# A decoder trunk on one core: the first panels behind each LayerNorm computed from the un-normalised residual and corrected afterwards

## The chip, the cores and the metric

The kernel runs on one core of one Trainium2 chip. The metric is device time in microseconds (us) of one execution. Before the change three runs took 1478.29, 1480.88 and 1474.98 us, median 1478.29. The names of the engines in the rows: PE is TensorE (PEld its weight loads), DVE is VectorE, ACT is ScalarE, POOL is GpSimd, SP is SyncE.

## The reference

Four layers over 272 tokens (16 meta tokens and 256 of the sequence) of width 1024. A layer is an attention mixer and a gated MLP with a causal convolution of width 3, and each is followed by a LayerNorm over the residual. The mixers are, in order, forgetting attention (fox), sliding-window attention (swa), latent attention (mla) and fox again.

```python
for i in range(DEPTH):
    kind, j = i % N_MIXERS, i // N_MIXERS
    ...
    h = layer_norm(DEEPNORM_ALPHA * h + mix, ln1_g[i], ln1_b[i])
    ffn = conv_glu_ffn(h, ffn_w_in[i], ffn_conv_w[i], ffn_conv_b[i], ffn_w_out[i], valid)
    h = layer_norm(DEEPNORM_ALPHA * h + ffn, ln2_g[i], ln2_b[i])

def layer_norm(x, g, b):
    mu = jnp.mean(xf, axis=-1, keepdims=True)
    var = jnp.mean(jnp.square(xf - mu), axis=-1, keepdims=True)
    return ((xf - mu) * lax.rsqrt(var + LN_EPS) * g + b).astype(x.dtype)
```

## The kernel before

Activations lie transposed: `h` holds the residual as eight chunks of 128 features by 272 tokens. A matrix stage is a list of panels; a panel makes 128 output features for all tokens in one PSUM bank. Float32 precision is kept by splitting: a weight unit of 128 x 1024 (all a panel needs in most stages) lands in `raw`, ScalarE copies it to `w_hi` in a shorter format (`split_hi`, L741), VectorE makes the rest `w_lo = raw - w_hi` (`split_lo`, L1129, shown by the profile as L1125). The activations have such a pair too, `h_hi` and `h_lo`. For each of the eight chunks k PE does three matmuls: hi x hi, lo x hi, hi x lo. A panel is thus 24 matmuls of 272 columns (66 in the down stage, whose panels contract 22 chunks).

Units come from memory through a ring of four slots in program order. Panel j of a stage carries along the split of the unit three panels ahead, on ScalarE and on VectorE, in the place that the panel has in their instruction streams; so the last three panels of a stage split the first three units of the next, and the first three panels of that one split its units 3 to 5. Four PSUM banks go round in most stages (two in `qk`, `q` and `qkv`). The counter `bank_free` rises by one when a panel has been evacuated; panel number p waits until it stands at p - 3, that is, until the panel four before it has left the bank. `panel_done` counts finished panels.

The stages of a layer are v, qk, o, up, down (fox), vk, q, o, up, down (swa), a, qkv, o, up, down (mla). Every o and every down stage ends in a LayerNorm, which I number n = 0 to 7; n even stands behind o, n odd behind down, and n = 7 is the last. What follows n = 0, 2, 4, 6 is an up stage; what follows n = 1, 3, 5 is vk, a and v.

The order on each engine is the order in which the code writes it. Around a LayerNorm it is this:

- PE (`output`, L509): the panels of o or down, then the moments: with a matrix of 1/1024 it sums `total`, `total_sq` and the last chunk over the features (L521 to L527), giving mean and mean square in banks 5 and 6. Then 40 filler matmuls on weights that are there (L534), whose result nobody reads. Then `leading_panels` (L381): the first three panels of the next stage (two in vk) are computed together, chunk by chunk, so that each chunk of `h` is used as soon as VectorE has made it (`h_ready`).
- VectorE (`output`, L1211): for each panel the split of a unit, `h = ALPHA*h - shift` (L1224) and the join `h + panel` (L1230, shown as L1125), which raises `bank_free`. Then it subtracts the mean from chunks 0 to 4 (`CENTER_DVE = 5`), makes the variance after the second, waits for ScalarE's square root, takes the reciprocal (L1247), and per chunk rescales (L1258) and makes `h_lo` (L1252).
- ScalarE: squares of each joined chunk (L827), copy of the mean (L847), square root (L851), `h_hi` (L859).
- POOL (`norm`, L1040): two running additions per chunk, `total` (L1051) and `total_sq` (L1056), then the centring of chunks 5 to 7 (L1061), then beta added to each chunk of `h` (L1065).

In the up stage a panel leaves PSUM through the convolution: ScalarE begins it (L1019, `conv_begun`), VectorE adds two shifted terms (L1488, L1490), and the second of these raises `bank_free`.

## Time and profile before

| | |
|---|---|
| runs | 1474.98 to 1480.88 us, median 1478.29 |
| profiled execution | 1474.03 us, span of its instructions 1472.2 us |
| mean granted TensorE clock | 0.972 |
| busy: PE, DVE, ACT, POOL | 1366.9, 1017.4, 789.1, 447.7 us (93%, 69%, 54%, 30% of the span) |
| bytes moved | 203.38 MB, 138 GB/s in the mean |

How to read the rows further down. A row of the timeline gives start, duration, engine, line, operation, output and inputs, how many such instructions were put together (x40), and in brackets how long the engine was idle before it and which instruction ended that. A row of the groups by line gives shapes, count, busy time, mean duration in ns, and idle time before. A row of the windows gives the stretch, its length, busy time and count for each engine, and then the granted clock (1.00 is full, 2.4 GHz) and the share of the DMA engines.

### The profile page before, as it was taken

How to read it: one execution, taken by the hardware profiler on the slowest of the kernel's cores; microseconds unless marked ns; L12 is line 12 of the kernel's file. 1: busy time of each engine (PE TensorE's matmuls, PEld its weight loads, DVE VectorE, ACT ScalarE, POOL GpSimd, SP SyncE). 2: the span in 40 equal slices, each digit the busy share in tenths (PEclk: the TensorE clock that was granted, in tenths of full speed). 3: DMA queues.
4: the chain of work that ended last, by engine and by line, in shares of the span. 5: the costliest groups of instructions: out<-in, count | busy, mean ns of one | idle time of the engine just before them, and what ended most of it. 6: DMA issues, size and time to landing. Idle time of an engine off the chain costs nothing.

```text
span 1472.2 us, 30684 instructions
## 1 busy us (share of the span) xinstructions
PE 1366.9 (93%) x10501; PEld 1293.0 (88%) x10501; DVE 1017.4 (69%) x2048; ACT 789.1 (54%) x1590; POOL 447.7 (30%) x371
## 2 busy tenths in 40 slices
PE   7899899999898899999986989999997999899996
PEld 6788799999776799999965789999987888799996
DVE  4664877766786787765786767776575665877765
ACT  4554466654455466654444546665444564566643
POOL 2000544423400554333510054433350002644323
PEclk9999999999998999999998999999999999999999
DMA  7231355556321346556340134655633322366562
GB/s 266 90 112 58 115 157 185 172 185 188 121 69 40 115 137 191 171 185 188 114 130 29 58 115 131 188 179 176 192 111 112 114 87 87 106 193 186 186 213 74
DMA packets 56934, 203.38 MB, mean 138 GB/s; under 512 B 6256, under 2 KB 8336, under 8 KB 56720
## 3 DMA queue, kind: packets, MB, share of 16 engines
q1 hardware_dynamic: 56784, 202.20, 43.9%
q8 instruction: 54, 0.88, 0.2%
q14 instruction: 32, 0.26, 0.1%
q0 software_dynamic: 64, 0.03, 0.0%
HBM read 201.13 MB, written 1.05 MB: 137 GB/s over the span
## 4 chain that ended last, share of the span: by engine, by line
PE 78%; DVE 10%; issue 6%; ACT 4%; POOL 1%; DMA 1%; ACTq 0%; SPq 0%; DVEq 0%; POOLq 0%
PE ps L374 21%; PE ps L378 20%; PE ps L377 20%; PE ps L458 3%; PE ps L487 3%; PE ps L394 2%; PE ps L397 2%; PE ps L398 2%; PE ps L505 2%; DVE h L1125 2%; DVE w_lo L1125 2%; ACT probs L791 2%; ACT w_hi L741 1%; DVE rstd L1247 1%; DMA raw<-in_weights 1%
## 5 line engine op out<-in xcount | busy, mean ns | idle before, releaser
L1125 DVE TENSOR_TENSOR w_lo<-raw,w_hi 128x1024 fp32r<-128x1024 f32 x378 | 464.3, 1230 | 235.2 <-ACT w_hi L741 234.0
L374 PE MATMUL ps<-h_hi,w_hi 128*128 128x272 f32 (+1 forms) x1752 | 511.2, 292 | 0.9 <-DVE q_rope L1334 0.9
L377 PE MATMUL ps<-h_lo,w_hi 128*128 128x272 f32 (+1 forms) x1752 | 503.6, 287 | 0.0
L378 PE MATMUL ps<-h_hi,w_lo 128*128 128x272 f32 (+1 forms) x1752 | 503.3, 287 | 0.0
L741 ACT ACTIVATE w_hi<-raw 128x1024 fp32r<-128x1024 f32 x378 | 396.5, 1050 | 159.7 <-PE ps L374 141.4
L374 PEld LDWEIGHTS ps<-h_hi,w_hi 128*128 128x128 f32 x1752 | 331.1, 189 | 3.1 <-DVE q_rope L1334 1.2
L377 PEld LDWEIGHTS ps<-h_lo,w_hi 128*128 128x128 f32 x1752 | 331.3, 189 | 1.0
L378 PEld LDWEIGHTS ps<-h_hi,w_lo 128*128 128x128 f32 x1752 | 331.0, 189 | 0.0
L1099 POOL TENSOR_TENSOR gated<-y 128x272 f32<-128x272 f32 x88 | 133.9, 1522 | 233.7 <-DVE y L1490 233.7
L374 PE MATMUL ps<-hid_hi,w_hi 128*128 128x272 f32 (+2 forms) x644 | 189.9, 295 | 4.4 <-DVE keys L1125 1.6
L377 PE MATMUL ps<-hid_lo,w_hi 128*128 128x272 f32 (+2 forms) x644 | 185.6, 288 | 0.0
L378 PE MATMUL ps<-hid_hi,w_lo 128*128 128x272 f32 (+2 forms) x644 | 185.5, 288 | 0.0
L1051 POOL TENSOR_TENSOR total<-h 128x272 f32<-128x272 f32 x8 | 13.4, 1673 | 461.3 <-DVE h L1125 461.3
L1019 ACT ACTIVATE y<-ps,cst 128x272 f32<-128x272 f32 x176 | 100.4, 570 | 81.1 <-PE ps L378 75.2
L374 PEld LDWEIGHTS ps<-hid_hi,w_hi 128*128 128x128 f32 x644 | 122.3, 190 | 7.1 <-DVE keys L1125 2.4
L377 PEld LDWEIGHTS ps<-hid_lo,w_hi 128*128 128x128 f32 x644 | 122.4, 190 | 0.4
L378 PEld LDWEIGHTS ps<-hid_hi,w_lo 128*128 128x128 f32 x644 | 122.5, 190 | 0.0
L791 ACT ACTIVATE probs<-scores,stats 16x16 f32<-16x16 f32 (+2 forms) x192 | 76.9, 401 | 71.4 <-DVE stats L1191 71.4
L1488 DVE SCALAR_TENSOR_TENSOR y<-ps,cst,y 128x271 f32<-128x271 f32 x176 | 87.3, 496 | 34.7 <-ACT y L1019 31.0
L1490 DVE SCALAR_TENSOR_TENSOR y<-ps,cst,y 128x270 f32<-128x270 f32 x176 | 87.8, 499 | 26.8 <-DVE y L1488 26.8
L374 PE MATMUL ps<-hid,w_hi 128*128 128x272 f32 (+1 forms) x288 | 82.2, 286 | 0.0
L377 PE MATMUL ps<-hid,w_hi 128*128 128x272 f32 (+1 forms) x288 | 82.2, 285 | 0.0
(155 smaller groups left out, 2134.6 us busy)
## 6 DMA issues: line engine op xcount, KB each, us to landing
raw<-in_weights SPq DMA_DIRECT2D x378, 512.0 KB, 3.6
cst<-in_consts SPq DMA_DIRECT2D x1, 1787.5 KB, 11.8
h<-in_x SPq DMA_DIRECT2D x2, 544.0 KB, 5.4
out<-h SPq DMA_DIRECT2D x8, 128.0 KB, 1.8
keys<-y POOLq DMA_DIRECT2D x2, 17.0 KB, 2.2
```

The costliest lines, as they stand in the source:

```text
L374: m = pe.matmul(b, whi, xhi, start=n == 0, stop=False)
L377: pe.matmul(b, whi, xlo, start=False, stop=False)
L378: m = pe.matmul(b, wlo, xhi, start=False, stop=n == len(tiles) - 1)
L458: m = pe.matmul(ps[0:hi - lo, 2 + s, SCOL[ch]:SCOL[ch + 1]], q[:, lo:hi], key[:, 0:hi], start=True, stop=True)
L487: return pe.transpose(b[0:keys_n, col:col + q], pr[0:q, c0:c0 + keys_n], ident[0:q, 0:q])
L741: act.activation(w_hi[slot][:], raw[slot][:], ACT.Copy).then_inc(hi_ready, 1)
L791: ins = act.activation(probs[0:r, hn % 4, PCOL[ch]:PCOL[ch] + hi], scores[0:r, s, SCOL[ch]:SCOL[ch + 1]], ACT.Exp, bias=stats[0:r, s, 1, c ...
L1019: act.activation(y[:, j, :], bank(pu + j), ACT.Identity, scale=col(2), bias=col(3)).then_inc(conv_begun, 1)
L1099: pool.tensor_tensor(gated[:], y[:, 2 * slot, :], y[:, 2 * slot + 1, :], ALU.mult).then_inc(gate_mul, 1)
L1125: return dve.tensor_tensor(out_, a_, b_, op)
L1488: own.link(dve.scalar_tensor_tensor(yj[:, 1:T], b[:, 0:T - 1], col(1), yj[:, 1:T], ALU.mult, ALU.add))
L1490: dve.scalar_tensor_tensor(yj[:, 2:T], b[:, 0:T - 2], col(0), yj[:, 2:T], ALU.mult, ALU.add).then_inc(bank_free, 1)
```

## The change

The normalised activation is rstd * (g*h) - rstd * mean * g + beta. A product with weights W can therefore be made from g*h, before mean and rstd are known, if W*g and W*beta are at hand: out = rstd * W(g*h) - (mean*rstd) * Wg + W*beta. The change does this for the first panels of each stage behind a LayerNorm: three of up, v and a, two of vk (`EARLY`).

- While the panels of o or down are joined, ScalarE writes `x_hi = g*h` for each chunk, and VectorE `x_lo`, its rest (`x_low`). Both have two further columns, g and beta, so a matmul has 274 columns.
- PE computes the early panels one after the other from `x_hi` and `x_lo`, right behind the last panel of o or down. The moment matmuls stand inside the first early panel, ahead of its chunk 6 (`MOMENTS_AT`). The filler matmuls are left out.
- VectorE corrects each early panel (`settle`) into an SBUF buffer (`early_out`), between its rescales, and makes the weight splits that the first panels of the next stage carried along (`split_early`) inside the normalisation too. The next stage's evacuation then reads `early_out` in place of the bank, in its old place in the order, and raises `bank_free` there.
- The two panels behind the early ones are led chunk by chunk from `h_hi` and `h_lo` (`lead=2` in place of 3; none in vk).
- POOL's two additions per chunk become one over `h` and the square together, 544 elements; VectorE centres three chunks and POOL five.

```diff
-CENTER_DVE = 5
+CENTER_DVE = 3
-WARM = 40
+QROW = T + 8
+MOMENTS_AT = 6
+EARLY = {"up": 3, "v": 3, "a": 3, "vk": 2}
...
+        x_parts = sb("x_parts", [P, 2, DC, QROW], F32R)[:, :, :, 0:T + 2]
+        x_hi, x_lo = x_parts[:, 0], x_parts[:, 1]
+        mean_rstd = mean_sq
+        early_out = (squares[:, 0, :], squares[:, 1, :], total)
...
 PE, leading_panels and gemm
-                    for j in range(count):
+                    for j in range(start, start + count):
                         b, slot = bank(p0 + j)[:, t0:T], (u0 + j) % RING
                         if k == 0:
                             if p0 + j >= BANKS:
                                 pe.wait_ge(bank_free, p0 + j - (BANKS - 1))
...
+                        led = isinstance(i, int) and i * s.body + j < early + lead
+                        if not led:
                             panel(s, u0, p0, i, j, rhs, ready, t0)
+                        elif i * s.body + j == early:
+                            leading_panels(s, u0, p0, rhs, ready, early, lead, t0)
...
 PE, output
-                    with pe.Fori(0, WARM // 4):
-                        for _ in range(4):
-                            pe.matmul(ps[:, 7, 0:T], w_hi[slot][:, 0:P], w_hi[slot][:, P:P + T], start=True, stop=True)
+                    def x_chunk(k):
+                        if k == MOMENTS_AT:
+                            moments()
+                        pe.wait_ge(x_ready, DC * n + k + 1)
+
+                    for j in range(EARLY[NEXT[n]]):
+                        panel(s, u1, p1, 0, j, lambda k: (x_hi[:, k, :], x_lo[:, k, :]), x_chunk, t0, T + 2)
...
 ScalarE, square and output
+                act.activation(x_hi[:, k, 0:T], h[:, k, :], ACT.Copy,
+                               scale=ln_par[:, n, 0, k:k + 1]).then_inc(x_hi_done, 1)
...
+                split_early(0)
                 act.wait_ge(mean_done, n + 1)
...
                 for k in range(DC):
+                    if k in (2, 6):
+                        split_early(k // 4 + 1)
...
 POOL, norm
-                    pool.tensor_tensor(total_sq, squares[:, 0, :] if k == 1 else total_sq, squares[:, k % 2, :],
-                                       ALU.add).then_inc(sq_added, 1)
+                    pool.tensor_tensor(totals[:], with_square(0) if k == 1 else totals[:], with_square(k),
+                                       ALU.add).then_inc(sums_added, 1)
...
 VectorE, gemm
+                        if is_early:
+                            dve.wait_ge(settled, before_early + j + 1)
+                        else:
+                            dve.wait_ge(panel_done, i * s.body + (p0 + j + 1))
+                        evac(i, j, early_out[j] if is_early else bank(p0 + j), i * s.body + (p0 + j))
...
 VectorE, output
+                    dve.scalar_tensor_tensor(x_lo[:, k, 0:T], h[:, k, :], ln_par[:, n, 0, k:k + 1],
+                                             x_hi[:, k, 0:T].bitcast(F32), ALU.mult,
+                                             ALU.subtract).then_inc(x_ready, 1)
...
+                    if k == 2:
+                        x_low(0)
+                    if k >= 2:
+                        x_low(k - 1)
...
+                def settle(j):
+                    b, u = ps[:, (p1 + j) % BANKS], early_out[j]
+                    dve.wait_ge(panel_done, p1 + j + 1)
+                    copy(g_and_b[:, j, :], b[:, T:T + 2])
+                    own.link(tt(u, b[:, 0:T], rstd[:], ALU.mult))
+                    own.link(dve.scalar_tensor_tensor(u, mean_rstd, g_and_b[:, j, 0:1], u, ALU.mult, ALU.subtract))
+                    dve.tensor_scalar(u, u, -1.0, g_and_b[:, j, 1:2], ALU.mult, ALU.add).then_inc(settled, 1)
+
+                x_low(DC - 1)
+                split_early(0)
                 dve.wait_ge(mean_copied, n + 1)
...
                 own.link(dve.reciprocal(rstd[:], rstd[:]))
+                own.link(tt(mean_rstd, mean, rstd[:], ALU.mult))
...
                     if k and not last:
                         lo_part(k - 1)
+                    if k == 2:
+                        settle(0)
+                    if k in (3, 6):
+                        split_early(k // 3)
+                    if k == 5:
+                        settle(1)
                 if not last:
                     lo_part(DC - 1)
+                    settle(2)
```

`own.link` raises a counter of the engine's own and lets the engine's next instruction wait for it.

Three places in the order of the instructions. The lines are those of each kernel's own file; w_hi0 is slot 0 of the ring.

PE between the o stage and the up stage of layer 0, before: behind the last panel of o the four moments, the fillers, and the first of the three leading panels.

```order
L378 MATMUL ps<-hid_hi,w_lo3 128x272
L521 MATMUL ps<-total,cst 128x272 [waits total_added,shift_ready]
L523 MATMUL ps<-y,cst 128x272 [waits sq_added]
L525 MATMUL ps<-h,cst 128x272 [waits bank_free]
L527 MATMUL ps<-squares,cst 128x272 [waits squared]
L532 UNCONDITIONAL_BRANCH [waits hi_ready]
L534 MATMUL ps<-w_hi0 128x272 x4
L532 REGISTER_ALU
L532 COMPARE_AND_BRANCH
L394 MATMUL ps<-h_hi,w_hi0 128x272 [waits lo_ready,bank_free,h_ready]
```

The same place in the change: chunk 5 of the first early panel (slot 0), the moments, and chunk 6.

```order
L397 MATMUL ps<-x_parts,w_hi0 128x274 [waits x_ready]
L400 MATMUL ps<-x_parts,w_hi0 128x274
L401 MATMUL ps<-x_parts,w_lo0 128x274
L553 MATMUL ps<-totals,cst 128x272 [waits sums_added,shift_ready]
L554 MATMUL ps<-totals,cst 128x272
L556 MATMUL ps<-h,cst 128x272 [waits bank_free]
L558 MATMUL ps<-h,cst 128x272 [waits squared]
L397 MATMUL ps<-x_parts,w_hi0 128x274 [waits x_ready]
```

The moments have moved from the end of the stage into the first early panel; 54 matmuls of early panels stand behind them, and the fillers are gone. Behind the last early panel (slot 2) PE comes to the two led panels, the fourth (slot 3) and the fifth (slot 0):

```order
L401 MATMUL ps<-x_parts,w_lo2 128x274
L417 MATMUL ps<-h_hi,w_hi3 128x272 [waits lo_ready,bank_free,h_ready]
L420 MATMUL ps<-h_lo,w_hi3 128x272
L421 MATMUL ps<-h_hi,w_lo3 128x272
L417 MATMUL ps<-h_hi,w_hi0 128x272 [waits lo_ready,bank_free]
L420 MATMUL ps<-h_lo,w_hi0 128x272
L421 MATMUL ps<-h_hi,w_lo0 128x272
L417 MATMUL ps<-h_hi,w_hi3 128x272 [waits h_ready]
```

Three matmuls of the fourth panel, and then the fifth panel's wait for `bank_free`; before the change the first three panels stood here, and their waits were for panels of the o stage.

VectorE at the last panel of o in layer 0 and behind it, before:

```order
L1125 TENSOR_TENSOR w_lo2<-raw2,w_hi2 128x1024 [waits hi_ready]
L1224 SCALAR_TENSOR_TENSOR h<-h,y 128x272
L1125 TENSOR_TENSOR h<-h,ps 128x272 [waits panel_done,dve_own]
L1125 TENSOR_TENSOR h<-h,y 128x272 [waits squared,mean_copied]
L1125 TENSOR_TENSOR h<-h,y 128x272
L1125 TENSOR_TENSOR rstd<-ps,y 128x272 [waits sq_mean_done,mean_squared]
L1125 TENSOR_TENSOR h<-h,y 128x272 x3
L1247 RECIPROCAL rstd<-rstd 128x272 [waits std_done]
```

The same in the change (x_parts is `x_hi` and `x_lo`):

```order
L1196 TENSOR_TENSOR w_lo2<-raw2,w_hi2 128x1024 [waits hi_ready]
L1306 SCALAR_TENSOR_TENSOR x_parts<-h,cst,x_parts 128x272 [waits x_hi_done]
L1322 SCALAR_TENSOR_TENSOR h<-h,y 128x272
L1196 TENSOR_TENSOR h<-h,ps 128x272 [waits panel_done,dve_own]
L1306 SCALAR_TENSOR_TENSOR x_parts<-h,cst,x_parts 128x272 [waits x_hi_done]
L1196 TENSOR_TENSOR w_lo3<-raw3,w_hi3 128x1024 [waits hi_ready]
L1196 TENSOR_TENSOR h<-h,y 128x272 [waits squared,mean_copied]
L1196 TENSOR_TENSOR h<-h,y 128x272
L1196 TENSOR_TENSOR rstd<-ps,y 128x272 [waits sq_mean_done,mean_squared]
L1196 TENSOR_TENSOR h<-h,y 128x272
L1362 RECIPROCAL rstd<-rstd 128x272 [waits std_done]
```

Each panel has an `x_low` ahead of L1322 (L1224 before), and between the last join and the first centring stand another `x_low` and a weight split.

VectorE at the end of the same normalisation in the change, from the last rescale to the evacuation of early panel 0 (L1613 raises `bank_free`); before, the last h_lo was followed by the split of the first panel of up:

```order
L1374 SCALAR_TENSOR_TENSOR h<-h,cst,rstd 128x272 [waits centered]
L1368 SCALAR_TENSOR_TENSOR h_lo<-h,cst,h_hi 128x272 [waits norm_hi] x2
L1346 COPY g_and_b<-ps 128x2 [waits panel_done]
L1196 TENSOR_TENSOR totals<-ps,rstd 128x272
L1348 SCALAR_TENSOR_TENSOR totals<-y,g_and_b,totals 128x272 [waits dve_own]
L1349 TENSOR_SCALAR totals<-totals,g_and_b 128x272 [waits dve_own]
L1611 SCALAR_TENSOR_TENSOR y<-h,cst,y 128x271 [waits conv_begun,settled]
L1613 SCALAR_TENSOR_TENSOR y<-h,cst,y 128x270 [waits dve_own]
```

The third settling stands between the last h_lo and the evacuation; the first two stand behind the rescales of chunks 2 and 5, and two weight splits behind those of chunks 3 and 6.

## Rows read from the trace of the kernel before

**Rows 1.** The page: the chain that ended last, by engine.

```profile
PE 78%; DVE 10%; issue 6%; ACT 4%; POOL 1%; DMA 1%; ACTq 0%; SPq 0%; DVEq 0%; POOLq 0%
```

**Rows 2.** Groups by line on PE, 196 to 330 us, in an up stage.

```profile
L374 PE MATMUL ps<-h_hi,w_hi 128*128 128x272 f32 x314 | 90.3, 288 | 0.0
```

**Rows 3.** Timeline of PE, first boundary: moments, fillers, first led matmul, next panel.

```profile
170.84 0.70 PE L521 MATMUL ps<-total,cst 128*128 128x272 f32 x2 [4.54 <-POOL total L1051]
...
174.17 5.75 PE L534 MATMUL ps<-w_hi 128*128 128x272 f32 x40
181.34 0.39 PE L394 MATMUL ps<-h_hi,w_hi 128*128 128x272 f32 x1 [1.42 <-DVE h_lo L1252]
...
190.47 0.28 PE L374 MATMUL ps<-h_hi,w_hi 128*128 128x272 f32 x1
...
190.84 0.28 PE L374 MATMUL ps<-h_hi,w_hi 128*128 128x272 f32 x1
```

**Rows 4.** Timeline of DVE, first boundary: reciprocal and last h_lo.

```profile
177.81 1.84 DVE L1247 RECIPROCAL rstd<-rstd 128x272 f32<-128x272 f32 x1
...
187.50 0.50 DVE L1252 SCALAR_TENSOR_TENSOR h_lo<-h,cst,h_hi 128x272 fp32r<-128x272 f32 x1 [0.18 <-ACT h_hi L859]
```

**Rows 5.** Groups by line over the span, DVE and ACT: durations.

```profile
L1125 DVE TENSOR_TENSOR w_lo<-raw,w_hi 128x1024 fp32r<-128x1024 f32 x378 | 464.3, 1230 | 235.2 <-ACT w_hi L741 234.0
L1490 DVE SCALAR_TENSOR_TENSOR y<-ps,cst,y 128x270 f32<-128x270 f32 x176 | 87.8, 499 | 26.8 <-DVE y L1488 26.8
L1283 DVE TENSOR_SCALAR y<-y 16x272 f32<-16x272 f32 x2 | 0.6, 279 | 0.0
L741 ACT ACTIVATE w_hi<-raw 128x1024 fp32r<-128x1024 f32 x378 | 396.5, 1050 | 159.7 <-PE ps L374 141.4
```

**Rows 6.** Windows: the four microseconds behind PE's wait in the first boundary.

```profile
171.00:173.00 2.00, 1.87 (x5) 1.21 (x5) 0.44 (x1) 0.43 (x1) 0.61 (x1) 0.63 0.85 246
173.00:175.00 2.00, 2.00 (x7) 1.53 (x7) 0.69 (x2) 0.83 (x2) 0.64 (x1) 0.52 0.04 16
```

**Rows 7.** Timeline of DVE, end of the first o stage: two joins, three panels apart.

```profile
163.14 0.44 DVE L1125 TENSOR_TENSOR h<-h,ps 128x272 f32<-128x272 f32 x1
...
171.03 0.44 DVE L1125 TENSOR_TENSOR h<-h,ps 128x272 f32<-128x272 f32 x1
```

**Rows 8.** Single lines over the span: shortest, median and longest, ns.

```profile
L1224 DVE SCALAR_TENSOR_TENSOR h<-h,y x56: 432/1008/1027, 154.9 to 1452.0; 128x272 f32<-128x272 f32 x56
L1056 POOL TENSOR_TENSOR y<-y,squares x40: 764/986/1501, 160.1 to 1453.0; 128x272 f32<-128x272 f32 x40
```

**Rows 9.** Timeline of POOL, first boundary: the two additions of a panel, and the centring.

```profile
161.06 1.75 POOL L1051 TENSOR_TENSOR total<-total,h 128x272 f32<-128x272 f32 x1
162.77 0.98 POOL L1056 TENSOR_TENSOR y<-y,squares 128x272 f32<-128x272 f32 x1
...
174.36 2.88 POOL L1061 TENSOR_TENSOR h<-h,y 128x272 f32<-128x272 f32 x3 [2.74 <-ACT y L847]
```

**Rows 10.** Timeline of DVE and ACT, first boundary: first centring, square root.

```profile
174.31 1.37 DVE L1125 TENSOR_TENSOR h<-h,y 128x272 f32<-128x272 f32 x2 [2.85 <-ACT y L847]
...
176.07 0.53 ACT L851 ACTIVATE rstd<-rstd,eps 128x272 f32<-128x272 f32 x1 [1.32 <-DVE rstd L1125]
```

**Rows 11.** Timelines of DVE and PE behind the three down stages: vk, a, v.

```profile
386.62 1.84 DVE L1247 RECIPROCAL rstd<-rstd 128x272 f32<-128x272 f32 x1
398.92 0.39 PE L374 MATMUL ps<-h_hi,w_hi 128*128 128x272 f32 x1 [0.95 <-DVE q_rope L1334]
...
721.22 1.84 DVE L1247 RECIPROCAL rstd<-rstd 128x272 f32<-128x272 f32 x1
738.05 0.49 PE L374 MATMUL ps<-h_hi,w_hi 128*128 128x272 f32 x1
...
1090.24 1.84 DVE L1247 RECIPROCAL rstd<-rstd 128x272 f32<-128x272 f32 x1
1113.57 0.49 PE L448 MATMUL ps<-cst,q_rope 128*16 128x128 f32 x3
```

More of the change, by code:

```diff
@@ L158, with early_of @@
 LAST_FROM = {"o": N_META - 2, "up": N_META - 2, "down": N_META}
-WARM = 40
+QROW = T + 8
+MOMENTS_AT = 6
+EARLY = {"up": 3, "v": 3, "a": 3, "vk": 2}
+EARLY_BEFORE = [sum(EARLY[NEXT[i]] for i in range(n)) for n in range(2 * DEPTH)]
+def early_of(layer, name):
+    if name not in EARLY or (layer == 0 and name != "up"):
+        return 0, 0
+    n = 2 * layer if name == "up" else 2 * layer - 1
+    return EARLY[name], EARLY_BEFORE[n]
 ROPES = [sum({"fox": 0, "swa": 1 + 8, "mla": 1 + 4}[k] for k in KINDS[:a + 1]) for a in range(DEPTH)]
@@ L216, in build_program @@
         gated = sb("gated", [P, T])
-        squares = sb("squares", [P, 2, T])
-        total = sb("total", [P, T])
+        totals = sb("totals", [P, 2, T])
+        g_and_b = sb("g_and_b", [P, 3, 2])
         rstd = sb("rstd", [P, T])
@@ L225, in c @@
             return cst[0:rows, a:b]
-        shift, total_sq, mean_sq, mean = (y[:, i, :] for i in range(4))
+        shift, mean_sq, mean = y[:, 0, :], y[:, 2, :], y[:, 3, :]
+        mean_rstd = mean_sq
+        total, total_sq = totals[:, 0, :], totals[:, 1, :]
+        early_out = (squares[:, 0, :], squares[:, 1, :], total)
         ident, ones = c("ident"), c("ones")
@@ L354, in _, with panel @@
         def _(pe):
-            def panel(s, u0, p0, i, j, rhs, ready, t0):
+            def panel(s, u0, p0, i, j, rhs, ready, t0, end=T):
                 pn = i * s.body + (p0 + j)
-                b = bank(p0 + j, s.banks)[:, t0:T]
+                b = ps[:, (p0 + j) % s.banks, t0:end]
                 if not (isinstance(pn, int) and pn < s.banks):
@@ L419, in gemm @@
                 elif lead:
-                    turn(0)
-                    turns(pe, s.turns, turn, first=1)
+                    unrolled = -(-(early + lead) // s.body)
+                    for i in range(unrolled):
+                        turn(i)
+                    turns(pe, s.turns, turn, first=unrolled)
                 else:
@@ L758, in turn @@
                     for j in range(s.body):
-                        for u in units_of(layer, name, i, j):
-                            split_hi(u)
+                        if not (isinstance(i, int) and i == 0 and j < early):
+                            for u in units_of(layer, name, i, j):
+                                split_hi(u)
                         if evac is not None:
@@ L845, in output, with split_early @@
                 square(n, 7)
+                last = n == 2 * DEPTH - 1
+                def split_early(j):
+                    if not last and j < EARLY[NEXT[n]]:
+                        for u in units_of((n + 1) // 2, NEXT[n], 0, j):
+                            split_hi(u)
+                split_early(0)
                 act.wait_ge(mean_done, n + 1)
@@ L1155, in gemm @@
                         turn(i)
+                elif early:
+                    turn(0)
+                    turns(dve, s.turns, turn, first=1)
                 else:
```

124 lines of the change are left out of this document (80 added, 44 removed).

## Prediction

> **What bounds the kernel now.** The chain that ended last says that TensorE is the kernel: 78% of the span on PE, 10% on VectorE [rows 1]. Inside a long stage there is nothing to win or to absorb: in the up stage from 196 to 330 us PE never waits [rows 2], so whatever a stage boundary loses or gains goes into the total as it is. The time to look at is therefore the seven boundaries where a LayerNorm stands between two matrix stages, four behind an o stage and three behind a down stage.
>
> In the first boundary (PE's timeline) the last useful matmul ends at 170.84 - 4.54 = 166.30, then come the moment matmuls, forty filler matmuls at L534, and at 181.34 the first matmul of the up stage; at 190.47 the three leading panels are over, 72 matmuls in 9.13 us, and then three take 0.37 us, so that a further panel of 24 takes 24 x 0.125 = 3.0 us [rows 3]. So five panels of the next stage are done at 190.47 + 6.0 = 196.5. **That moment, counted from the start of the reciprocal at 177.81 [rows 4], is my yardstick: 18.7 us.** VectorE paces this part: from the reciprocal to the end of the last h_lo at 188.0 it is busy for 10.2 us [rows 4].
>
> **What the change removes.** The forty fillers per boundary go. They stood in time that PE had to wait anyway (it still idled 1.42 us behind them [rows 3]), so this is worth nothing. On the last norm and on all others VectorE centres three chunks and not five; behind the variance it then waits for ScalarE's square root and no longer for its own queue.
>
> **What it moves.** Three panels of the next stage (two before vk) run on g times the residual. All matmuls from chunk 6 of the first of these on stand behind the moment matmuls, and then 54 of them, 54 x 0.125 = 6.8 us, cover the wait of 181.34 - 174.17 = 7.2 us [rows 3]. That would be the gain. What takes it back is the next step: the fourth and fifth panel are led together, and the fifth goes into the bank of the first early panel. Its first matmul waits for a bank_free count that the settling does not raise; it is raised only when VectorE evacuates early panel 0 in the next stage, which in VectorE's order stands behind the whole normalisation and the last settling. So PE does three matmuls of panel four and then stands.
>
> **The new chain on VectorE, from the reciprocal to that evacuation.**
> - The norm as now: 10.2 [rows 4].
> - mean times rstd: 0.44, as a join, which is a two-operand operation of that size [rows 7], and 0.15 for the hand-over to the next instruction on its own engine, 0.6. (The 0.15 is the idle time in front of L1490, 26.8 us over 176 [rows 5].)
> - Three settlings. Each is a tiny copy (0.1), a product from PSUM (0.44 [rows 7]), an operation of the form of L1490 (0.50), a tensor_scalar (0.28) [rows 5], and two hand-overs of 0.15: 1.6 each, 4.8.
> - Two weight splits that used to stand in the stage, at 1.23 [rows 5]: 2.5.
> - The evacuation of early panel 0 in the up stage, two operations at 0.50 and a hand-over: 1.15. ScalarE's share of it lies under the last settling.
>
> Sum 19.25. Three other moves cost nothing in it. POOL centres five chunks and not three, at 2.88 / 3 = 0.96 each [rows 9], but beside the reciprocal, and the fourth chunk is wanted only behind the first settling. ScalarE converts the moved units while VectorE settles. SP's loads wait for the moved splits, but the units they fetch are wanted only after PE's stand.
>
> Behind it 45 matmuls of the two led panels, 5.6. And PE starts them after a long stand: 19.25, and 177.81 - 174.17 = 3.6 from the end of the moments to the reciprocal, less the 6.8 of early work, 16 us. The windows show what that does: after 4.54 us without a matmul the granted clock was 0.63 and 0.52 of full, which is the 1.2 GHz level, over four microseconds [rows 6]. Four microseconds at half speed lose 2.0. From the reciprocal to five panels: 19.25 + 5.6 + 2.0 = 26.9, against 18.7 now: 8.2 later.
>
> **How late the reciprocal itself is, behind an o stage.** There VectorE and POOL set the pace: three panels take 171.03 - 163.14 = 7.9 us, 2.63 each, and the last join begins at 171.03 [rows 7], 4.7 us after PE's last matmul. Into this tail the change puts one more VectorE operation per panel (x_low, about 0.45 when it follows another directly), two at panel 2. POOL's two additions become one of twice the length. They get in VectorE's way: L1224 takes 1.01 in the median and 0.43 at its shortest [rows 8], and POOL's two additions take 1.75 and 0.98 [rows 9], where the shortest takes 0.76 [rows 8]. I let the doubled addition cost VectorE twice the present 0.5, so 0.45 + 0.5 per panel over six panels and one extra x_low: 6 x 0.95 + 0.45 = 6.2. Then ScalarE squares chunk 7 and makes its x_hi (0.5 each, as its 0.53 in [rows 10]), converts the weights of one unit (1.05), VectorE splits that unit (1.23) [rows 5], and only then looks at the mean: 171.03 + 6.2 + 0.4 = 177.6 for the end of the last join, and 177.6 + 2.05 + 1.25 = 180.9 for the first centring, in place of 174.31 [rows 10]. From first centring to reciprocal, ended by the square root, 176.07 + 0.53 - 174.31 and a little for the hand-over, 2.35 [rows 10]. The reciprocal starts at 183.3, **5.5 late**. Each o boundary costs 5.5 + 8.2 = 13.7, four 54.8.
>
> Here the Trainium skill ("SBUF — State Buffer", on who interferes with whom) is stricter than my 0.5: the port pair that VectorE and GpSimd share is an exclusive lock, held for a whole instruction, and an operation of VectorE with two SBUF inputs takes part in it. By that page x_low would wait for all of POOL's doubled addition; twice POOL's shortest such operation would make a panel 1.2 + 1.5 + 0.43 + 0.43 + 0.4 = 4.0 us (an estimate), 1.3 and not 0.95 over today's, and the sum some 8 us higher. The norm loop speaks against taking it as it stands: POOL's adding of beta runs beside it, and VectorE still makes a rescale and an h_lo every (188.0 - 177.81 - 1.84) / 8 = 1.04 us [rows 4]. I keep the 0.95.
>
> **Behind a down stage** there is room in the panels, and only the end counts. The last join moves by 0.95 (the x_low of chunk 6 and POOL's longer addition), and the same steps follow it: reciprocal 1.9 late. PE's own detour, 18 early matmuls ahead of the moments (18 x 0.125 = 2.25 us), is covered by these steps; without them it would be the delay.
> - a: 1.9 + 18.1 + 0.5 (its evacuation) + 5.6 + 2.0 + 1.2 for the six sum matmuls = 29.3, against 738.05 + 3.0 - 721.22 = 19.8 [rows 11]: 9.5 later.
> - v: 1.9 + 18.1 + 0.44 + 5.6 + 2.0, and about 1.9 for the value transposes that now come in a heap, 29.9 against 1113.57 - 1090.24 = 23.3 [rows 11]: 6.6.
> - vk has two early panels and no led ones; the first q panel waits for the same count. Two settlings and one split: 1.9 + 10.2 + 0.6 + 3.2 + 1.2 + 0.44 = 17.5 against 398.92 - 386.62 = 12.3 [rows 11], and the half clock: 7.2.
>
> **Sum:** 54.8 + 9.5 + 6.6 + 7.2 - 1 (two centrings less at the very end) = 77. The profiled execution took 1474.0, which gives 1551; the median of the runs shown, 1478.3, stands 4.3 above it and gives 1555. I forecast 1553.
>
> **Bounds.** Behind o the reciprocal could be only 2.5 late (x_low alone, POOL not in the way) or 11 (the doubled addition stops VectorE three times as long as now). Settlings may take 1.3, the bare operations without hand-overs, or 2.0. The clock may cost nothing, if the led matmuls happen to meet it high, or a little more than 2. Low ends together: 2.5 + 18.35 + 5.6 - 18.7 = 7.75 at each of the four, about 15 for the three others, less the 1 of the end, +45; high ends: 11 + 20.45 + 5.6 + 2.2 - 18.7 = 20.6 at each of the four, about 28 for the others, +109. The low end on the profiled 1474.0 and the high end on the median 1478.3 give 1519 and 1587; I take 1518 to 1588.
>
> **The rivals.**
> 1. *The norm is hidden* (faster). If early panel 0 is evacuated before PE has run its 54 matmuls, PE goes straight on: each boundary gives back 6.8, less the late reciprocals: 7 x 6.8 - 4 x 5.5 - 3 x 1.9 = 20, so 1454. It decides at whether VectorE needs less than about 7 us from the moments to that evacuation. Against it: the norm alone, which all of this stands behind, takes 10.2 [rows 4]. For it speaks only that PE's idle time is there to be filled. Chance 0.06.
> 2. *The bank is not what ends last* (no difference). If the led pair could start with the first h_lo, it would follow VectorE's chunks: 10.2 + 0.6 + 3.2 + 2.5 + 0.75 = 17.3 in place of 18.7. With an unchanged tail four boundaries gain 1.4 and the rest comes out even, 1468 to 1480; with the late tail 1490. Against it: the wait stands in the program. Chance of landing within 0.5%: 0.06.
> 3. *The forecast*, with its bounds: 0.88.
>
> A measurement of this kernel tells some 0.5% from nothing; the forecast is ten times that. The range holds the forecast's bounds and leaves out the two rivals and part of the tails.
>
> **What would show it.** In the profile after: PE idle for about 16 us in each boundary, ended by an operation of VectorE's evacuation (L1613 in the up stage), in front of the second matmul group of L417; the granted clock near 0.5 behind it; between the reciprocal and that L1613 about 19 us of VectorE nearly without idling; behind o, a panel of VectorE at 3.6 us; POOL's additions near 2 to 3 us. It would be wrong if L417 waits for h_lo and not for an evacuation, or if the reciprocal starts less than 2 us late.

## The result, and the profile after

The change makes the kernel slower by 5.1%: 1552.6 us (median of four runs, 1551.1 to 1553.0) against 1476.6 for the kernel before, run beside it; ratio 1.0508, 95% interval 1.0482 to 1.0534. The profiled execution has a span of 1551.2 us, 79.0 more than before (the medians are 76.0 apart), and a mean granted clock of 0.929 in place of 0.972.

The page of the changed kernel begins like this (engine, busy us, share of the span, instructions), and its chain of waits, by engine, like this:

```profile
PE 1361.7 (88%) x10221; PEld 1286.9 (83%) x10221; DVE 1092.1 (70%) x2183; ACT 816.1 (53%) x1653; POOL 422.5 (27%) x339
PE 71%; DVE 19%; ACT 5%; issue 4%; DMA 1%; ACTq 0%; DVEq 0%; SPq 0%
```

PE does no more than before (1361.7 us busy, 1366.9 before), in a longer span. The chain [rows 1] has lost 7 points on PE and gained 9 on VectorE. The waits of PE name the place (engine, line, what it waited for: us in all, times, longest):

```profile
PE ps L417 <- DVE y L1613: 49.7, 4, 12.6
PE ps L397 <- DVE q_rope L1457: 14.4, 1, 14.4
PE ps L417 <- DVE hid_lo L1516: 12.3, 1, 12.3
PE ps L417 <- DVE q_rope L1423: 12.1, 1, 12.1
```

L417 is the led pair's matmul, L1613 the evacuation of the up stage that raises `bank_free`. Four up stages, a (L1516), v (L1423) and vk (L397 behind L1457) each have one stand of 12.1 to 14.4 us, 88.5 in all. The first of them, in PE's timeline (start, duration, engine, line, operation, in brackets the idle time and its end; the first moment matmul, the first led one, the end of the stand, the sixth panel):

```profile
178.64 1.25 PE L553 MATMUL ps<-totals,cst 128*128 128x272 f32 x2 [2.59 <-POOL totals L1124]
...
189.83 0.29 PE L417 MATMUL ps<-h_hi,w_hi 128*128 128x272 f32 x1
...
202.99 0.59 PE L417 MATMUL ps<-h_hi,w_hi 128*128 128x272 f32 x1 [12.62 <-DVE y L1613]
...
210.76 0.29 PE L397 MATMUL ps<-h_hi,w_hi 128*128 128x272 f32 x1
```

PE has done its 54 early matmuls by 189.8, does three of panel four, and stands until 202.99. VectorE in that time (the last x_low, the split behind it, the reciprocal, the first settling's four rows, a rescale, a split, the evacuation):

```profile
180.52 0.50 DVE L1306 SCALAR_TENSOR_TENSOR x_parts<-h,cst,x_parts 128x272 fp32r<-128x272 f32 x1 [0.91 <-ACT x_parts L884]
181.47 1.23 DVE L1196 TENSOR_TENSOR w_lo<-raw,w_hi 128x1024 fp32r<-128x1024 f32 x1 [0.45 <-ACT w_hi L780]
...
185.48 1.85 DVE L1362 RECIPROCAL rstd<-rstd 128x272 f32<-128x272 f32 x1
...
190.18 0.15 DVE L1346 COPY g_and_b<-ps 128x2 f32<-128x2 f32 x1
190.25 0.43 DVE L1196 TENSOR_TENSOR h<-ps,rstd 128x272 f32<-128x272 f32 x1
190.71 0.50 DVE L1348 SCALAR_TENSOR_TENSOR h<-y,g_and_b,h 128x272 f32<-128x272 f32 x1
191.25 0.47 DVE L1349 TENSOR_SCALAR h<-h,g_and_b 128x272 f32<-128x272 f32 x1
191.64 0.49 DVE L1374 SCALAR_TENSOR_TENSOR h<-h,cst,rstd 128x272 f32<-128x272 f32 x1
...
192.47 1.21 DVE L1196 TENSOR_TENSOR w_lo<-raw,w_hi 128x1024 fp32r<-128x1024 f32 x1
...
201.90 0.49 DVE L1611 SCALAR_TENSOR_TENSOR y<-h,cst,y 128x271 f32<-128x271 f32 x1
202.43 0.50 DVE L1613 SCALAR_TENSOR_TENSOR y<-h,cst,y 128x270 f32<-128x270 f32 x1
```

It works from 181.47 on without a gap of 0.2 us; the evacuation ends at 202.93, and PE's next matmul starts 0.06 later. Behind the stand a window shows PE's clock (stretch, length, busy us and count of PE, PEld, DVE, ACT, POOL, then the granted clock):

```profile
204.00:206.00 2.00, 2.00 (x11) 2.00 (x10) 1.52 (x2) 1.24 (x2) 1.46 (x2) 0.50 0.03 8
```

0.50 is the 1.2 GHz level: 11 matmuls in 2 us, where it is 18 at full clock (run 2 below). And one panel of VectorE in the first o tail, where [rows 7, 8] had 2.63 from join to join (split, x_low, shift, join; then POOL's addition):

```profile
172.64 1.22 DVE L1196 TENSOR_TENSOR w_lo<-raw,w_hi 128x1024 fp32r<-128x1024 f32 x1
173.77 1.57 DVE L1306 SCALAR_TENSOR_TENSOR x_parts<-h,cst,x_parts 128x272 fp32r<-128x272 f32 x1
175.27 0.43 DVE L1322 SCALAR_TENSOR_TENSOR h<-h,y 128x272 f32<-128x272 f32 x1
175.73 0.44 DVE L1196 TENSOR_TENSOR h<-h,ps 128x272 f32<-128x272 f32 x1
...
173.35 1.69 POOL L1124 TENSOR_TENSOR totals<-totals,h 128x544 f32<-128x544 f32 x1 [1.76 <-ACT h L879]
```

From the join at 172.28 to the one at 175.73 it is 3.45, and 3.47 in the panels ahead of it. x_low takes 1.57 while POOL adds, and 0.50 at 180.52 where POOL does nothing.

### The profile page after: what moved, and what is told of

It reads as the page before. It is cut to its first block, busy times and chain, and to the rows that moved or that the text cites. A ratio compares the mean times of both kernels' runs of the same rounds, so it can differ in the third digit from the quotient of the medians.

```text
span 1551.2 us, 30044 instructions
## 1 busy us (share of the span) xinstructions
PE 1361.7 (88%) x10221; PEld 1286.9 (83%) x10221; DVE 1092.1 (70%) x2183; ACT 816.1 (53%) x1653; POOL 422.5 (27%) x339
## 4 chain that ended last, share of the span: by engine, by line
PE 71%; DVE 19%; ACT 5%; issue 4%; DMA 1%; ACTq 0%; DVEq 0%; SPq 0%
PE ps L397 19%; PE ps L401 19%; PE ps L400 19%; DVE w_lo L1196 4%; PE ps L489 3%; PE ps L518 3%; PE ps L417 2%; DVE h L1196 2%; DVE x_parts L1306 2%; PE ps L420 2%; PE ps L421 2%; PE ps L536 2%; DVE h_lo L1368 2%; ACT probs L832 1%; DVE h L1374 1%
## 5 line engine op out<-in xcount | busy, mean ns | idle before, releaser
L397 PE MATMUL ps<-h_hi,w_hi 128*128 128x272 f32 (+1 forms) x1656 | 486.7, 294 | 14.4 <-DVE q_rope L1457 14.4
L401 PE MATMUL ps<-h_hi,w_lo 128*128 128x272 f32 (+1 forms) x1656 | 479.0, 289 | 0.0
L400 PE MATMUL ps<-h_lo,w_hi 128*128 128x272 f32 (+1 forms) x1656 | 478.8, 289 | 0.0
L397 PEld LDWEIGHTS ps<-h_hi,w_hi 128*128 128x128 f32 x1656 | 316.4, 191 | 16.7 <-DVE q_rope L1457 14.6
L400 PEld LDWEIGHTS ps<-h_lo,w_hi 128*128 128x128 f32 x1656 | 316.3, 191 | 1.2
L401 PEld LDWEIGHTS ps<-h_hi,w_lo 128*128 128x128 f32 x1656 | 315.8, 191 | 0.0
L397 PE MATMUL ps<-hid_hi,w_hi 128*128 128x272 f32 (+2 forms) x644 | 191.3, 297 | 8.1 <-DVE w_lo L1196 4.4
L1087 ACT ACTIVATE y<-ps,cst 128x272 f32<-128x272 f32 x164 | 94.2, 574 | 120.2 <-PE ps L401 101.1
L1124 POOL TENSOR_TENSOR totals<-h 128x544 f32<-128x544 f32 x8 | 12.1, 1513 | 502.2 <-ACT h L879 502.2
L397 PEld LDWEIGHTS ps<-hid_hi,w_hi 128*128 128x128 f32 x644 | 123.0, 191 | 12.4 <-issue 6.8
L1124 POOL TENSOR_TENSOR totals<-totals,h 128x544 f32<-128x544 f32 x40 | 73.3, 1834 | 154.6 <-ACT h L879 154.6
L417 PE MATMUL ps<-h_hi,w_hi 128*128 128x272 f32 (+1 forms) x104 | 38.1, 366 | 84.2 <-DVE y L1613 49.7
L1613 DVE SCALAR_TENSOR_TENSOR y<-ps,cst,y 128x270 f32<-128x270 f32 x164 | 81.8, 499 | 24.5 <-DVE y L1611 24.4
```

Of the source, the lines that this page charges most:

```text
L397: m = pe.matmul(b, whi, xhi, start=n == 0, stop=False)
L400: pe.matmul(b, whi, xlo, start=False, stop=False)
L401: m = pe.matmul(b, wlo, xhi, start=False, stop=n == len(tiles) - 1)
L417: m = pe.matmul(b, whi, xhi, start=k == 0, stop=False)
L1087: act.activation(y[:, j, :], fresh(a, "up", pu, i, j), ACT.Identity, scale=col(2), bias=col(3)).then_inc(conv_begun, 1)
L1124: pool.tensor_tensor(totals[:], with_square(0) if k == 1 else totals[:], with_square(k), ALU.add).then_inc(sums_added, 1)
```

## The experiments

Gains are counted from 1552.6 for versions of the changed kernel and from the kernel before in the same call for versions of that one.

**1. The bank comes free with its settling.**

```diff
-                if not (isinstance(pn, int) and pn < s.banks):
+                if isinstance(pn, int) and pn in SETTLED_FREES:
+                    pe.wait_ge(settled, SETTLED_FREES[pn])
+                elif not (isinstance(pn, int) and pn < s.banks):
                     pe.wait_ge(bank_free, pn - (s.banks - 1))
```

(The same in `leading_panels`. `SETTLED_FREES`, a table above it, gives for each panel that reuses an early panel's bank the number of settlings to wait for.)

> The changed kernel, but a panel that reuses an early panel's bank waits for the settling that has read that bank, and not for an evacuation in the next stage; nothing is computed otherwise. My theory (the bank count is what ends TensorE's stand): the stand of 12 to 14 us in front of the fifth panel goes, the led pair follows VectorE's h_lo chunks, five panels are done about 1 to 2 us behind the last settling or the last h_lo and not 25.3 us behind the reciprocal, and the clock meets them high. Worth about 9 us at six boundaries and 2 to 5 at the one before vk: 1490 to 1500 us. What is left over the kernel before (15 to 25 us) is the late reciprocal behind o. Rival (h_lo, weights or the clock would have held the pair as long): within 5 us of the changed kernel's 1552. Second rival (all that is late is this stand): equal to the kernel before, 1477.

Measured: 1515.4 us, ratio to the kernel before 1.0269 [1.0241, 1.0296]: 37 back, where 52 to 62 were expected. The stands are gone, so both rivals fall, and the mechanism holds; the size was missed. The waits of PE in this version (its L428 is the led pair, L406 the panels behind), two rows of PE and two of VectorE in the first boundary, and two windows:

```profile
PE ps L428 <- DVE w_lo L1207: 21.2, 6, 3.7
PE ps L406 <- DVE w_lo L1207: 15.0, 12, 2.9
```

```profile
193.28 0.48 PE L428 MATMUL ps<-h_hi,w_hi 128*128 128x272 f32 x1 [3.46 <-DVE w_lo L1207]
207.00 0.54 PE L406 MATMUL ps<-h_hi,w_hi 128*128 128x272 f32 x1 [2.70 <-DVE w_lo L1207]
```

```profile
191.92 1.21 DVE L1207 TENSOR_TENSOR w_lo<-raw,w_hi 128x1024 fp32r<-128x1024 f32 x1
205.62 1.23 DVE L1207 TENSOR_TENSOR w_lo<-raw,w_hi 128x1024 fp32r<-128x1024 f32 x1 [0.61 <-ACT w_hi L791]
```

```profile
194.00:196.00 2.00, 2.00 (x10) 2.00 (x10) 1.96 (x6) 1.55 (x3) 2.00 (x3) 0.50 0.73 252
208.00:210.00 2.00, 2.00 (x10) 2.00 (x10) 1.84 (x3) 0.31 (x1) 1.56 (x1) 0.50 0.77 260
```

The led pair now waits for the weight split that stands between VectorE's rescales, and a later panel for one that stands behind all three evacuations of the early panels and ScalarE's share of them: 36.2 us in 18 waits. After both pauses of this boundary the clock is at 0.50 again, so "the clock meets them high" was wrong. Five panels are done 16.2 us behind the reciprocal (184.92 to 201.12), 2.5 sooner than before and near the 17.3 that rival 2 of the prediction gives for this case; but its sum ended there, and left out what the three evacuations in a row do to the panels behind.

**2. Work for PE in the stand.**

```diff
                         panel(s, u1, p1, 0, j, ..., x_chunk, t0, T + 2)
+                    nxt = u1 + EARLY[NEXT[n]]
+                    pe.wait_ge(hi_ready, nxt + 1)
+                    with pe.Fori(0, 22):
+                        for _ in range(4):
+                            pe.matmul(ps[:, 7, 0:T], w_hi[nxt % RING][:, 0:P], w_hi[nxt % RING][:, P:P + T],
+                                      start=True, stop=True)
```

> The changed kernel with 88 more filler matmuls behind the moment matmuls of each norm that has early panels, ahead of the led pair, into the spare bank: the wait stays, TensorE works through most of it. If the stand costs a half clock behind it besides its own length, as the prediction put it at 2.0 us a boundary, seven boundaries give back 14: 1538 to 1540. Rival (the half clock lies where VectorE sets the pace anyway): 1552, within 3 us. If the filling is too long by the time that the bank comes free, slower by what it overruns.

Measured: 1536.6 us, ratio 1.0411 [1.0384, 1.0439]: 16.0 back, 2.3 a boundary. From reciprocal to reciprocal it is 2.0, 0.8, 2.3 and 2.5 less at the four o boundaries. The same stretch as above in this version:

```profile
204.00:206.00 2.00, 2.00 (x18) 2.00 (x17) 1.35 (x3) 1.38 (x2) 1.21 (x2) 1.00 0.00 0
```

Eighteen matmuls in 2 us: the half clock behind the stand was a cost of its own, of the size put down for it.

**3. POOL's additions cut short in the changed kernel.**

```diff
+                    if k == 1:
+                        own.link(pool.memset(totals[:], 0.0))
-                    pool.tensor_tensor(totals[:], ..., with_square(k), ALU.add)
+                    pool.tensor_tensor(totals[:, :, 0:8], ..., with_square(k)[:, :, 0:8], ALU.add)
```

> The changed kernel with POOL's additions of the column sums cut to 8 of 272 columns; the mean and the variance then lack six of eight chunks in the other columns, all other work and all waits stand. My theory (the doubled addition on POOL stops VectorE's x_low and the additions beside it): a panel of VectorE behind o goes from 3.47 us to between 2.4 and 3.0, the reciprocal starts about 5 us earlier at four boundaries and about 0.5 at three: 1527 to 1533. Rival (only x_low's own time and the longer order of steps make the tail late): 3 us or less, 1549 to 1552. The strict reading of the Trainium skill (page SBUF — State Buffer, who interferes with whom) gives the upper end of the gain: x_low at its 0.5 us everywhere.

Measured: 1513.4 us, ratio 1.0237 [1.0212, 1.0262]: 39 back where 20 to 25 were expected. The three rows behind the split in a panel of VectorE, and POOL's:

```profile
166.24 0.49 DVE L1308 SCALAR_TENSOR_TENSOR x_parts<-h,cst,x_parts 128x272 fp32r<-128x272 f32 x1
166.65 0.43 DVE L1324 SCALAR_TENSOR_TENSOR h<-h,y 128x272 f32<-128x272 f32 x1
167.12 0.44 DVE L1198 TENSOR_TENSOR h<-h,ps 128x272 f32<-128x272 f32 x1
...
165.82 0.58 POOL L1126 TENSOR_TENSOR totals<-totals,h 128x16 f32<-128x16 f32 x1 [1.79 <-ACT h L879]
```

x_low is at 0.49, and the joins are 2.37 apart (167.12 to 169.49). From the first join of the o stage to the reciprocal it takes 26.55 us, 33.14 in the changed kernel and 27.97 before: 6.6 at each of four boundaries, 26. Three down tails give 1.7 each (66.38 before the edit, 64.70 with it), 5. For the remaining 8 the clock is the likely place: PE's busy time lost to a clock below full (busy time times what the clock lacks of 1, over windows of 2 us through the span) falls from 63.5 to 46.7; before it was 31.6. The panel came out just below the lowest that was expected, and the clock had not been counted at all.

**4. Three centrings on VectorE, in the kernel before.**

```diff
-CENTER_DVE = 5
+CENTER_DVE = 3
```

> The kernel before with one part of the change alone: VectorE centres three chunks of a norm, and POOL the other five, at all eight norms. If the two centrings stand on the path to the reciprocal, it starts about 1.1 us earlier (five centrings end behind ScalarE's square root now, three would not) at eight norms: 1467 to 1470 us. Rival (POOL's fourth and fifth centring then come late, or the square root ended last already): no change, 1474 to 1479.

Measured: 1468.4 us, ratio 0.9928 [0.9906, 0.9950]: 8.7 less. As expected, and faster than both kernels; from the last join to the reciprocal it takes 5.65 in place of 6.78 behind o, and 4.00 in place of 5.18 behind down. This part of the change was a gain; in the changed kernel it shows by itself only at the last norm, with 4.03 from the last join to the reciprocal in place of 5.19.

**5. POOL's addition cut in two again, in the changed kernel.**

```diff
-                    pool.wait_ge(squared, 8 * n + k + 1)
...
-                    pool.tensor_tensor(totals[:], one, two, ALU.add).then_inc(sums_added, 1)
+                    pool.tensor_tensor(total, one[:, 0], two[:, 0], ALU.add).then_inc(total_added, 1)
+                    pool.wait_ge(squared, 8 * n + k + 1)
...
+                    pool.tensor_tensor(total_sq, one[:, 1], two[:, 1], ALU.add).then_inc(sums_added, 1)
```

> The changed kernel with POOL's one doubled addition made two again, as in the kernel before: the residual's as soon as the panel is joined, the square's when ScalarE has it; nothing else. If an operation of VectorE with two operands in SBUF stands until POOL's running operation has ended (x_low ended 0.3 us behind POOL's addition in the changed kernel's rows), the earlier half falls beside the weight split and x_low meets a shorter rest: a panel of VectorE behind o goes from 3.47 us to 2.9 to 3.1, the reciprocal 2.5 to 3.5 us earlier at four boundaries: 1538 to 1543. Rival (what counts is POOL's total time, however it is cut): 1549 to 1556. Second rival (each of two additions holds up one operation of VectorE, as two did before): a panel of 3.6 to 3.8, 1556 to 1562.

Measured: 1548.2 us, ratio 1.0479 [1.0447, 1.0512], 0.8 under the first rival's range and 5 over the theory's; the panel, which stays at 3.46, speaks for the first rival. The two operations of VectorE and the two of POOL in one panel:

```profile
170.11 1.01 DVE L1310 SCALAR_TENSOR_TENSOR x_parts<-h,cst,x_parts 128x272 fp32r<-128x272 f32 x1
171.04 1.00 DVE L1326 SCALAR_TENSOR_TENSOR h<-h,y 128x272 f32<-128x272 f32 x1
...
169.13 1.68 POOL L1125 TENSOR_TENSOR totals<-totals,h 128x272 f32<-128x272 f32 x1 [0.85 <-DVE h L1200]
170.78 0.97 POOL L1129 TENSOR_TENSOR totals<-totals,h 128x272 f32<-128x272 f32 x1
```

x_low now takes 1.01 and the shift 1.00: each meets one addition and loses 0.5. The joins are 3.46 apart, as with the one long addition. The interval overlaps that of the changed kernel (1.0482 to 1.0534), so the 4.4 that it is faster by are hardly clear of noise. None of them is in the tail behind o; behind a down stage the reciprocal comes 0.5 to 0.6 sooner (from the first join 65.8 to 65.9 in place of 66.38), and PE's time lost to the clock is 53.3 in place of 63.5.

**6. Reliefs 1 and 3 together.** The edits are those of 1 and 3.

> Both reliefs together on the changed kernel: the bank comes free with its settling, and POOL's additions of the column sums take 8 of 272 columns (mean and variance lack six of eight chunks in the other columns). Theory (stand and late tail are two separate losses): the tail gives back 6.6 us at four boundaries and 0.6 at three on top of the 1515 of the first relief: 1485 to 1489; if the clock that came back with each adds too, the two gains add in full, 1552.6 - 37 - 39 = 1476 to 1480, equal to the kernel before. Rival (they are one loss in two places): 1505 or more. In every case not below the kernel before by more than 5, since VectorE still has three settlings and x_low more to do.

Measured: 1481.1 us, ratio 1.0025 [1.0004, 1.0046], between the two numbers of the theory: 71.5 back, where the two alone gave 37.2 and 39.2. (With the 1.7 that run 3 shows at three boundaries, in place of the expectation's 0.6, the first sum comes to 1484.) The stand and the tail are two losses, nearly independent.

**7. POOL's additions cut short in the kernel before.** The edit is that of 3, for both of its additions.

> The kernel before with POOL's two additions a panel cut to 8 of 272 columns (mean and variance lack six of eight chunks in the other columns), all else as it was. Theory (POOL's additions hold up L1224 there too): L1224 at 0.43 us everywhere, a panel behind o from 2.63 to about 2.05 us, the reciprocal 3.5 earlier at four boundaries: 1461 to 1465. With it the late tail of the changed kernel can be split: what POOL costs in both, what the doubling adds, what x_low takes by itself. Rival (TensorE's matmuls or ScalarE's square end those joins as well): 1473 to 1479.

Measured: 1454.7 us, ratio 0.9854 [0.9823, 0.9885]: 22.6 less, more than the 14 expected. The panel:

```profile
158.26 1.22 DVE L1128 TENSOR_TENSOR w_lo<-raw,w_hi 128x1024 fp32r<-128x1024 f32 x1
159.39 0.44 DVE L1227 SCALAR_TENSOR_TENSOR h<-h,y 128x272 f32<-128x272 f32 x1
159.87 0.44 DVE L1128 TENSOR_TENSOR h<-h,ps 128x272 f32<-128x272 f32 x1
...
158.42 1.11 POOL L1054 TENSOR_TENSOR total<-total,h 128x8 f32<-128x8 f32 x1 [0.49 <-DVE h L1128]
159.50 0.39 POOL L1059 TENSOR_TENSOR y<-y,squares 128x8 f32<-128x8 f32 x1
```

The joins are 1.96 to 1.97 apart (157.91 to 159.87 here), and the last join stands 5.40 ahead of the reciprocal in place of 6.78. PE waits only 0.63 for POOL ahead of the first moment matmul, where it was 4.54 [rows 3], and runs the moments at a granted clock of 1.00, where [rows 6] had 0.63 and 0.52: two of them take 0.62 us and not 1.11. That second part was missing from the expectation. So the fair partner of version 6 is this one, and against it the changed kernel with both reliefs is still 26 us slower. These 26 were not taken apart.

**8. The shift ahead of the split, in the kernel before with three centrings.**

```diff
                     for j in range(s.body):
+                        swap = name in ("o", "down") and i * s.body + j >= 2
+                        if swap:
+                            before(i, j)
                         split_units(layer, name, i, j)
-                        if before is not None:
+                        if before is not None and not swap:
                             before(i, j)
```

> The kernel before with three centrings on VectorE and, in the o and down stages, the shift's subtraction (L1224) put ahead of the weight split and not behind it; nothing is computed otherwise. In the kernel before, POOL's first addition starts beside the split, ends some 0.5 us behind it and holds up L1224 by 0.57. Theory: directly behind the join L1224 meets only the end of POOL's second addition, and the join, which reads PSUM, is not held: a panel behind o of 2.1 to 2.4 in place of 2.63, the reciprocal 1.5 to 3 us earlier at four boundaries: 1456 to 1462. Rival (POOL's additions hold up whatever VectorE operation with two SBUF operands comes next, so their time is paid wherever they fall): 1465 to 1471, as with three centrings alone; a second rival, the hand-over of 0.15 that L1224 now waits out ahead of the split, adds 4 us: 1472.

Measured: 1465.4 us, ratio 0.9911 [0.9891, 0.9930]; version 4 had 0.9928, and the intervals overlap. The panel:

```profile
162.53 0.42 DVE L1125 TENSOR_TENSOR h<-h,ps 128x272 f32<-128x272 f32 x1
162.88 0.66 DVE L1227 SCALAR_TENSOR_TENSOR h<-h,y 128x272 f32<-128x272 f32 x1
163.58 1.68 DVE L1125 TENSOR_TENSOR w_lo<-raw,w_hi 128x1024 fp32r<-128x1024 f32 x1
165.19 0.42 DVE L1125 TENSOR_TENSOR h<-h,ps 128x272 f32<-128x272 f32 x1
...
163.20 0.98 POOL L1051 TENSOR_TENSOR total<-total,h 128x272 f32<-128x272 f32 x1
164.14 1.76 POOL L1056 TENSOR_TENSOR y<-y,squares 128x272 f32<-128x272 f32 x1
```

The shift has fallen from 1.01 to 0.66 and the split has risen from 1.32 to 1.68; the joins are 2.66 apart. The first rival holds: POOL's time is paid by whichever VectorE operation with two operands in SBUF comes next.

## Why the prediction was right, point by point

Forecast 1553, measured 1552.6, and the places and the mechanism are the ones named. That the sum is met to half a microsecond is luck: the four o boundaries took 6.2 us less than forecast and the three others 5.2 more. The steps one by one, in the first boundary unless said otherwise:

| step | predicted | measured |
|---|---|---|
| a panel of VectorE behind o | 3.6 | 3.47 |
| reciprocal late behind o (first join to reciprocal, 33.14 - 27.97) | 5.5 | 5.2 |
| reciprocal late behind down (first join to reciprocal, 66.38 - 64.28) | 1.9 | 2.1 |
| PE's stand | 16 | 12.6 |
| POOL's addition | 2 to 3 | 1.7 |
| reciprocal to the evacuation's end (202.93 - 185.48) | 19.25 | 17.45 |
| 45 led matmuls with the half clock (210.76 - 202.99) | 7.6 | 7.8 |
| reciprocal to five panels (before 18.7) | 26.9 | 25.3 |
| the end of the kernel (last join to last reciprocal, 4.03 - 5.19) | -1 | -1.2 |

**The bank** (shown by 1): the stands in front of the led pair were ended by L1613 and went with the wait. Rivals 1 and 2 of the prediction fall with it. The stand is 3.4 shorter than the 16: VectorE's chain was shorter by 1.8, the 54 early matmuls took 7.8 and not 6.8 (182.01 to 189.83; the granted clock was 0.59 from 182 to 184 us), and the three matmuls of panel four take another 0.5. Only the first of the three changes the total.

**The chain on VectorE** was 1.8 too long. The largest part is the norm's own operations: 10.2 taken over from before, 9.4 now (17.45 less settlings, splits, mean times rstd and evacuation). Before, rescales were held up while POOL added beta; the line gives count, shortest, median and longest in ns:

```profile
L1258 DVE SCALAR_TENSOR_TENSOR h<-h,cst,rstd x64: 494/649/730, 179.7 to 1468.5; 128x272 f32<-128x272 f32 x64
```

In the changed kernel no rescale takes more than 0.51 (191.64 above), and only some h_lo are held up. The rest, 1.0, is in how I added: durations, and 0.15 for each hand-over. In the settling's rows above, an operation that needs the one before starts 0.03 to 0.04 behind its end (190.25 + 0.43 to 190.71, 190.71 + 0.50 to 191.25), and one that doesn't starts 0.08 ahead of it (190.18 + 0.15 to 190.25). A settling thus took 1.46 and not 1.6.

**The late reciprocal behind o** came out at the size given, but one of its reasons was wrong. Runs 3 and 7 split it: a panel takes 1.97 with short additions in the kernel before and 2.37 in the changed one, so x_low by itself is 0.40 (0.45 predicted). POOL adds 0.66 before (2.63) and 1.10 after (3.47), so 0.44 more (0.5 predicted). I laid that to the addition being doubled in length. Run 5 shows that the length of one addition is not the reason: cut in two, the same columns cost the same. What changed is that VectorE has one more operation with two operands in SBUF for POOL to meet. Before, the second addition fell beside the join, which reads PSUM and stays at 0.42 to 0.44 in all versions.

The rule I had set against my number (the Trainium skill, "SBUF — State Buffer", on who interferes with whom) describes this well: x_low, which takes 0.50 alone, ends 0.3 us behind POOL's addition, 175.34 against 175.04, and operations that read PSUM are untouched. By that rule the 0.50 would come whole behind the addition; here 0.2 of it overlaps. My argument from the norm loop was no evidence against it, for there a rescale or h_lo beside POOL's adding of beta is held up too, to 0.73 at most from 0.49. What the rule was worth in my working, 4.0 a panel, was nonetheless too much: it puts the whole addition (1.5) and then all of x_low (0.43) behind the split. In the rows the addition starts 0.42 ahead of x_low (173.35, 173.77), and from x_low's start to the shift's it is 1.50 in all.

**Behind a down stage** the 1.9 came out at 2.1, in the two parts that it was added from. PE's last matmul of the first down stage and VectorE's last join, before and after:

```profile
380.29 0.29 PE L378 MATMUL ps<-hid,w_lo 128*128 128x272 f32 x1
381.44 0.44 DVE L1125 TENSOR_TENSOR h<-h,ps 128x272 f32<-128x272 f32 x1
```

```profile
394.58 0.29 PE L401 MATMUL ps<-hid,w_lo 128*128 128x272 f32 x1
396.68 0.44 DVE L1196 TENSOR_TENSOR h<-h,ps 128x272 f32<-128x272 f32 x1
```

The join begins 0.86 behind PE's end before and 1.81 after: 0.95 later, as put down. From there to the reciprocal it is 6.32 in place of 5.18, 1.1 more.

**The half clock**: 14 predicted, 16.0 given back by run 2.

**The sum.** From reciprocal to reciprocal the changed kernel takes longer by 8.7, 11.0, 9.0, 14.5, 9.0, 12.3 and 6.4 us (the differences of its eight starts 185.48, 403.00, 539.72, 757.58, 932.23, 1150.08, 1338.13, 1542.17 against those before, 177.81, 386.62, 512.39, 721.22, 881.41, 1090.24, 1266.01, 1463.68). Counted as in the prediction (each difference less the late reciprocal that ends it, plus the one that it begins with), that gives 11.8 to 12.6 at each of the four o boundaries (13.7 predicted), 7.9 before vk (7.2), 11.4 before a (9.5) and 9.2 before v (6.6). The o boundaries are 6.2 under the forecast together, the others 5.2 over it. In the first o boundary the 11.8 are the 5.2 of the late reciprocal and the 6.6 by which five panels come later behind it (25.3 against 18.7). Behind the others more time went at half clock than the 2.0 put down: PE's time lost to the clock, counted as in run 3, is 13.1 in place of 7.6 us up to the next reciprocal at vk, 18.1 in place of 9.7 at a and 12.6 in place of 8.8 at v. At a part of this lies in the attention stage: from 81 to 95 us behind the fourth reciprocal the changed kernel's PE is at half clock, where the kernel before and run 5 have about 7 us of it, and run 5, with the same stand, needs 4.6 less between the fourth and the fifth reciprocal. What vk and v have over the forecast was not taken apart. Behind the last reciprocal 0.5 is lost (9.02 to the end in place of 8.54). And 2.5 of the 79.0 are no part of the change: the first o stage's first join already comes 2.5 late (152.34 against 149.84), out of the first attention stage, where the order of the work was not changed. In the profiled execution of run 4, in which nothing ahead of that place differs either, it comes 2.7 late.

**What it means for the change.** The early matmuls did cover PE's wait, as meant. But behind a LayerNorm VectorE sets the pace, and the change gives it an x_low per chunk, three settlings and the splits to do there. Run 6 shows that without the wait on the bank, and with POOL out of the way, the changed kernel only draws level with one that still has POOL in its way.

## What to carry to other kernels

Work that is moved to fill one engine's wait must not add to the engine that the wait is for: count what the pacing engine gets, before what the idle one saves. When a buffer is copied out early so that it can be used again, move the signal that frees it to the copy; left at its old consumer, it holds the next user for as long as if nothing had been copied. A gain inside a loss is found by running each part alone: three centrings in place of five are worth 8.7 us here and cost one number.

## What was not expected of the hardware

- POOL is held up by VectorE as much as the other way round. In run 7 an addition of 8 columns takes 1.11 us when it starts beside VectorE's split (158.42 above) and 0.39 when it starts 0.11 behind the start of a shorter operation (159.50).
- Moving POOL's meeting point (run 8) or cutting its work in two (run 5) changes nothing in the sum: 0.66 to 0.69 a panel in the kernel before and 1.09 to 1.10 in the changed one, counted from runs 7 and 3. Fewer columns helped (runs 3 and 7), and the joins, which read PSUM, show no such loss.
- The granted clock spreads a small shift. The versions of the changed kernel lose 45.6 to 65.6 us of PE's busy time to it over the whole span, also in attention stages that no edit touches: between the fourth and the fifth reciprocal 18.1 us in the changed kernel and 12.5 in run 5. Several us of the gains of runs 3 and 5 probably come from there; no run shows it by itself.
